# The opening of each layer in another order, the bias in three steps, and the tables in a place of their own

**Trace summary.** One profiled execution on the slowest core, in us unless ns is written; L12 is line 12 of the kernel. 1 busy time (PEld: TensorE's weight loads), 2 busy tenths in 40 slices (PEclk: granted clock), 3 DMA queues, 4 the chain that ended last, 5 costly groups with the idle time before them and its releaser, 6 DMA issues.

```text
span 1828.5 us, 32801 instructions; the slowest of 8 cores (1811.9 to 1828.5 us)
## 1 busy us (share of the span) xinstructions
PE 1605.5 (88%) x11665; PEld 1006.7 (55%) x11724; DVE 1150.0 (63%) x2352; ACT 995.2 (54%) x1794; POOL 620.2 (34%) x823
## 2 busy tenths in 40 slices
PE   1378989869999999999996688898699999999998
PEld 1245666545555555555553355566466665656665
DVE  0246576648873789469821557576599459946972
ACT  1466666546662556347722566665566536735750
POOL 1134343515540455024410324344054224503430
PEclk9789999989999999999997799999899999999999
DMA  9963120239994699638486100000296658657745
GB/s 163 256 127 56 27 46 14 34 50 157 154 146 78 103 155 141 111 53 139 79 148 124 10 1 1 1 1 15 61 152 105 109 118 145 102 99 139 134 81 129
DMA packets 66054, 172.20 MB, mean 94 GB/s; under 512 B 14176, under 2 KB 21348, under 8 KB 64872
## 3 DMA queue, kind: packets, MB, share of 16 engines
q0 software_dynamic: 49312, 142.86, 48.7%
q1 hardware_dynamic: 16584, 27.24, 5.0%
HBM read 301.42 MB, written 11.49 MB: 171 GB/s over the span
## 4 chain that ended last, share of the span: by engine, by line
PE 66%; ACT 9%; DMA 8%; DVE 7%; issue 7%; SPq 1%; POOL 1%; ACTq 0%; DVEq 0%; POOLq 0%
PE ps_qkv L431 21%; PE ps_pv L684 16%; PE ps_scores L431 15%; PE ps_ring L431 10%; DMA sb_OV<-w_ffn_in 3%; DMA sb_OV<-w_ada 2%; ACT sb_OV L801 2%; DMA sb_OV<-lngb 2%; ACT sb_OV L731 1%; DVE sb_OV L1098 1%; ACT sb_OV L749 1%; PE ps_scores L557 1%; DVE sb_OV L1100 1%; DMA sb_OV<-w_ffn_out 1%; DVE sb_OV L1003 1%
## 5 line engine op out<-in xcount | busy, mean ns | idle before, releaser
L431 PE MATMUL ps_qkv<-sb_OV 128*128 128x370 bf16 (+4 forms) x2700 | 477.9, 331 | 26.4 <-DMA sb_OV<-w_ffn_in 9.5
L1256 POOL TENSOR_TENSOR sb_OV<-sb_OV 128x368 bf16<-128x368 f32 (+2 forms) x264 | 260.4, 987 | 497.1 <-ACT sb_OV L868 494.2
L431 PEld LDWEIGHTS ps_qkv<-sb_OV 128*128 128x128 bf16 x2720 | 263.0, 99 | 210.1 <-issue 51.8
L431 PE MATMUL ps_scores<-sb_OV 128*128 128x370 bf16 (+2 forms) x2112 | 363.6, 325 | 0.0
L684 PE MATMUL ps_pv<-sb_OV 128*128 128x368 bf16 (+2 forms) x2112 | 346.3, 326 | 12.2 <-DVE sb_XT L1076 6.2
L431 PE MATMUL ps_ring<-sb_OV 128*128 128x256 bf16 (+2 forms) x2214 | 284.1, 286 | 28.7 <-DVE sb_XT L1064 9.9
L863 ACT ACTIVATE sb_OV<-ps_qkv,sb_small 128x368 f32<-128x368 f32 (+2 forms) x264 | 175.5, 667 | 241.2 <-PE ps_qkv L431 240.6
L684 PEld LDWEIGHTS ps_pv<-sb_OV 128*128 128x128 bf16 x2112 | 207.5, 98 | 148.4 <-issue 18.4
L431 PEld LDWEIGHTS ps_scores<-sb_OV 128*128 128x128 bf16 x2112 | 206.3, 98 | 136.4 <-issue 1.9
L431 PEld LDWEIGHTS ps_ring<-sb_OV 128*128 128x128 bf16 x2216 | 204.6, 100 | 97.3 <-issue 46.7
L863 ACT ACTIVATE sb_OV<-ps_scores,sb_small 128x368 f32<-128x368 f32 (+2 forms) x264 | 175.7, 666 | 75.4 <-PE ps_scores L431 75.3
(11 more groups left out here) (125 smaller groups left out, 1480.0 us busy)
## 6 DMA issues: line engine op xcount, KB each, us to landing
sb_OV<-w_ffn_in POOLq DMA_DIRECT2D x132, 512.0 KB, 7.8
sb_OV<-w_ffn_out POOLq DMA_DIRECT2D x48, 704.0 KB, 9.0
sb_OV<-w_ada POOLq DMA_DIRECT2D x48, 256.0 KB, 6.8
sb_OV<-w_ada POOLq DMA_DIRECT2D x16, 512.0 KB, 5.4
sb_XT<-xT SPq DMA_DIRECT2D x3, 2048.0 KB, 20.9
yT<-sb_XT SPq DMA_DIRECT2D x2, 2944.0 KB, 14.9
sb_OV<-w_ada POOLq DMA_DIRECT2D x4, 1024.0 KB, 25.8
sb_XT<-xT SPq DMA_DIRECT2D x4, 1024.0 KB, 22.1
```

The lines of the kernel that those rows point to most:

```text
L431: ins = e.matmul(out, a, b, start=i == 0, stop=i == len(pairs) - 1)
L1256: e.tensor_tensor(actT[:, f, o:o + B.OW], conv[0][v % NCV][:, 0:B.OW], conv[1][v % NCV][:, 0:B.OW], ALU.mult)._wait_ge(*ACT_SILU.at((A.n, ...
```

**Starting point.**

| | before |
|---|---|
| time, median of 3 runs | 1937.83 us (1827.12 to 2057.27) |
| the profiled execution | 1830.04 us, span 1828.5 us |
| TensorE busy | 1605.5 us (88%) |
| VectorE, ScalarE, GpSimd busy | 1150.0, 995.2, 620.2 us |
| 67.00 to 89.16 us (layer 0's opening) | TensorE busy 8.99 us, granted clock 0.58 |
| 981.60 to 1015.04 us (layer 1's opening) | TensorE busy 11.60 us, granted clock 0.67 |
| layer-norm table of layer 1 | issued 984.78 us, 21.56 us in the chain that ended last |

**Task.**

```python
h = _rmsnorm(x, p['g_attn']) * (1 + sc_a) + sh_a
q, k, v, zu, zv = jnp.split(h @ p['w_in'], IN_SPLITS, axis=-1)
q = _rope(_rmsnorm(q.reshape(b, t, N_HEADS, HEAD_DIM), p['g_q']), pos)
k = _rope(_rmsnorm(k.reshape(b, t, N_KV_HEADS, HEAD_DIM), p['g_k']), pos)
a_out = attend(q, k, v, p['sinks'])
u = jax.nn.gelu(zu)
vg = _layernorm(jax.nn.gelu(zv).reshape(b, t, GMLP_GROUPS, GMLP_GW), p['ln_g'], p['ln_b'])
s_out = _spatial_gate(u, vg, p['w_s'], p['b_s'])   # masked chunk product + bias b_s
x = x + g_a * (jnp.concatenate([a_out, s_out], axis=-1) @ p['w_out'])
```

**Patch.** Four things are edited.

- The opening's list of steps. Block 0's projection and rotary come first (in layer 1 ahead of the gelus), then block 1's projection; a first product of tile 1 (`zv1`) is drawn into the opening; block 1's rotary comes behind its layer norm. The two openings are no longer the same.
- The bias becomes three steps: `wst` (masked weights), `bias` (first small product and the sum), `bz` (second small product and its copy, now behind tile 2's norm).
- The tables move to memory that the down products leave alone. Layer 1's tables are loaded during layer 0's last down products, once the last up product has been consumed.
- GpSimd waits for the layer-norm table only at the first layer norm, not before the first rotary.

```diff
+    def heads_of(B):
+        return [("qn", B, 0), ("rope", B, 0)]
-    steps = gelus(tiles[0]) if l == 1 else front[0] + gelus(tiles[0]) + front[1]
-    for B in blks[0:2]:
-        steps += [("qkv", B, 0), ("ss", B, 0), ("qn", B, 0), ("rope", B, 0)]
-        if B is blks[0]:
-            steps += [("bias", tiles[0], 0)]
-    steps += [("lnst", B, 0) for B in tiles[0].full] + [("lnr", tiles[0], 0)] + [("xh", B, 0) for B in tiles[0].full] + [("tqk", blks[0], 0)]
-    steps += [("sq", tiles[2], 0), ("nrm", tiles[2], 0)]
+    b0, b1, T0, T1 = blks[0], blks[1], tiles[0], tiles[1]
+    zv0, u0, u1 = gelus(T0)
+    zv1 = ("zv", T1.full[0], 0)
+    own = [("qkv", b0, 0), ("ss", b0, 0)] + heads_of(b0)
+    if l == 0:
+        steps = front[0] + [zv0, u0, u1] + front[1] + own + [("lnst", b1, 0), ("wst", T0, 0), zv1, ("qkv", b1, 0)]
+    else:
+        steps = own + [zv0, u0, ("lnst", b1, 0), ("qkv", b1, 0), u1, ("wst", T0, 0), zv1]
+    steps += [("bias", T0, 0), ("lnr", T0, 0), ("ss", b1, 0), ("xh", b1, 0)] + heads_of(b1)
+    steps += [("tqk", b0, 0), ("sq", tiles[2], 0), ("nrm", tiles[2], 0), ("bz", T0, 0)]
...
             gl = gelus(after) if after else []
+            if i == 0:
+                gl = [gl[2], gl[1], gl[3]]
...
         rstd = ca.take([256], F32)
+        lng = ca.take([2, 512], F32)
+        gqk = ca.take([640], F32)
+        cosN = ca.take([20, 16], F32)
+        sinN = ca.take([20, 16], F32)
         late = ca.off
...
-                e.wait_ge(*LNG_IN.at(l))
                 for kind, X, arg in steps:
...
+                        if B.fi == 0:
+                            e.wait_ge(*LNG_IN.at(l))
                         g = gz[B.fi % 2]
...
+            def load_tables(l):
+                e.dma_start(out=cosN, ...).then_inc(*TAB_IN.up((l, "cos"), 16))
+                e.dma_start(out=sinN, ...).then_inc(*TAB_IN.up((l, "sin"), 16))
+                e.dma_start(out=gqk, ...).then_inc(*TAB_IN.up((l, "gqk"), 16))
+            def load_lng(l):
+                e.dma_start(out=lng, ...).then_inc(*LNG_IN.up(l, 16))
...
                 for A in passes:
+                    if A.last and l == 0:
+                        e.wait_ge(*POOL_ACT.at((A.n, 2 * NF - 1)))
+                        e.wait_ge(*PE_MOD.at((1, 47)))
+                        load_tables(1)
+                        load_lng(1)
```

More of the change, by code:

```diff
@@ L304, in build_nc @@
         vf32 = ca.take([128], F32)
-        lng = ca.take([2, 512], F32)
-        gqk = ca.take([640], F32)
         WsT = ca.take([2, 4, 128], BF16)
-        cosN = ca.take([20, 16], F32)
-        sinN = ca.take([20, 16], F32)
         bst = ca.take([4, 6], F32)
@@ L346, in build_nc @@
         conv = [[cb.take([390], F32) for _ in range(NCV)] for _ in range(2)]
+        WA = [cb.take([8, 128], BF16) for _ in range(NWA)]
         assert cb.off >= late
@@ L349, in build_nc @@
         WD = [cb.take([NF, 128], BF16) for _ in range(NWD)]
-        WA = [cb.take([8, 128], BF16) for _ in range(NWA)]
         ccS = cb.take([44, 32], F32)
@@ L529, in attention @@
                         ins.then_inc(*PE_BIAS.up(l))
+                    elif kind == "bz":
                         e.wait_ge(*DVE_BIAS.at(l))
@@ L786, in attention @@
                             *PE_U.at((T.n, arg))).then_inc(*ACT_U.up((T.n, arg)))
-                    elif kind == "bias":
+                    elif kind == "wst":
                         if l == 0:
                             e.activation(small[:, 128:144], small[:, 128:144], AF.Exp)._wait_ge(*C_IN.at("all")).then_inc(*SILU_C.up(1))
+                    elif kind == "bz":
                         e.activation(bz[:, :, :], S[:, :, :], AF.Copy)._wait_ge(*PE_BZ.at(l)).then_inc(*ACT_BZ.up(l))
@@ L971, in attention @@
                             e.scalar_tensor_tensor(WsT[:, i, :, :], msk[:, mi[0], mi[1]:mi[1] + 1, :].to_broadcast([128, 4, 128]), 0.0, heads(wstmp[i], 4, 128), ALU.is_ge, ALU.mult).then_inc(*DVE_WST.up((l, i)))
+                    elif kind == "bias":
                         e.wait_ge(*BST_IN.at(l))
@@ L1298, in _ @@
             e.dma_start(out=idf[:], in_=I["ident"][:, :]).then_inc(*C_IN.up("all", 16))
+            def load_tables(l):
+                e.dma_start(out=cosN, in_=I["cosN"].rearrange("p (b d) -> p b d", d=16)).then_inc(*TAB_IN.up((l, "cos"), 16))
+                e.dma_start(out=sinN, in_=I["sinN"].rearrange("p (b d) -> p b d", d=16)).then_inc(*TAB_IN.up((l, "sin"), 16))
+                e.dma_start(out=gqk, in_=I["gqk"][:, l * 640:(l + 1) * 640]).then_inc(*TAB_IN.up((l, "gqk"), 16))
+            def load_lng(l):
+                e.dma_start(out=lng, in_=I["lngb"][:, l * 1024:(l + 1) * 1024].rearrange("p (a n) -> p a n", a=2)).then_inc(*LNG_IN.up(l, 16))
             def attention(l):
@@ L1307, in attention @@
                 e.dma_start(out=bstage[0:2, :, :], in_=I["bs2"][:, l * 1024:(l + 1) * 1024].rearrange("p (a n) -> p a n", a=2)).then_inc(*BST_IN.up(l, 16))
-                e.dma_start(out=cosN, in_=I["cosN"].rearrange("p (b d) -> p b d", d=16)).then_inc(*TAB_IN.up((l, "cos"), 16))
-                e.dma_start(out=sinN, in_=I["sinN"].rearrange("p (b d) -> p b d", d=16)).then_inc(*TAB_IN.up((l, "sin"), 16))
-                e.dma_start(out=gqk, in_=I["gqk"][:, l * 640:(l + 1) * 640]).then_inc(*TAB_IN.up((l, "gqk"), 16))
                 if l == 0:
+                    load_tables(0)
                     e.wait_ge(*WZV_IN.at(0))
@@ L1315, in attention @@
                     load_x(3, 768, 1024)
-                e.dma_start(out=lng, in_=I["lngb"][:, l * 1024:(l + 1) * 1024].rearrange("p (a n) -> p a n", a=2)).then_inc(*LNG_IN.up(l, 16))
+                if l == 0:
+                    load_lng(0)
                 if l == 0:
```

**Estimate beforehand.** TensorE was taken to bound the kernel (88% of the span), but to wait in the openings. Gains of 19 us (layer 1) and 7 us (layer 0), less 2 us, gave 1827 - 24 = 1803 us, range 1792 to 1818 us (8 in 10).

**Effect.** New time over old: 0.9859, so faster.

The changed kernel takes 1799.8 us (median of 4 runs, 1798.91 to 1801.23). Runs in which one die was held back are left out of the comparison; against the others of before (1824.36 and 1827.12 us) the ratio is 0.9859, 95% interval 0.9835 to 0.9882. That is 1.41%, or 25.7 us of 1825.7 us.

A forecast was written before the change was run, and what follows sets the result against it.

The forecast's parts named there:

- 2 us taken off for the steps behind: Whole kernel: 2 us deducted from the 26 us gain of both openings, for the steps behind them.
- the gain is waiting that disappears: Both openings: no arithmetic is removed, so the gain is TensorE's waits going away, 26 us together.
- the four waits of 12.5 us: Layer 0's opening: TensorE's waits of 3.04 + 1.50 + 1.56 + 6.39 us, of which some 5 us stay.
- the term of 7 us: Layer 0's opening: 7 us gained, as some 5 us of 12.5 us of waits stay.
- layer 1's term of 19 us: Layer 1's opening: 21.3 us of TensorE's waits less 2.5 us left, 19 us gained.
- layer 1's last two waits "hang on one DMA": Layer 1's opening: waits of 9.46 and 6.33 us both hang on the layer-norm table, for which GpSimd idles 20.23 us.
- That waiting would go, and none come back in the blocks that follow: Blocks after both openings: if old waits are only traded for new ones and down weights are held up, about 1835 us.
- the way to end slower: Layer 0's down products: early tables hold up down weights and openings only trade waits, then about 1835 us.
- the bad case: The slower ending, about 1835 us: 7 us of early table traffic holds up down weights, openings only trade waits.
- the likely one: Whole kernel: 26 us gained in the openings, 2 us taken off, likeliest time 1803 us.

**Where the prediction held, and the steps that failed.**

The forecast was 1803 us, with 1792 to 1818 us: 19 us of waiting gone in layer 1's opening and 7 us in layer 0's, 2 us taken off for the steps behind, so 24 us less than an undisturbed 1827 us. Measured were 1799.8 us and a gain of 25.7 us.

**The main cause.** Each opening was held by two things at once, and the change removed both. ScalarE can square block 1's projection only after TensorE has made that projection and GpSimd has cast block 0. In layer 1, counted from the opening's first product on the slowest core of each run:

| kernel | projection ends | cast ends | square starts |
|---|---|---|---|
| before | 17.2 us | 26.5 us | 26.6 us |
| tables early, old order | 17.6 us | 9.8 us | 17.7 us |
| new order, tables late | 6.3 us | 25.3 us | 25.4 us |
| both | 6.3 us | 6.6 us | 6.7 us |

The later of the two decides every time, and what comes behind the square, up to the transposes of block 1, takes nearly the same in all four: 18.3 to 19.4 us (medians of the eight cores). So layer 1's opening went from 46.1 to 36.4 us with the tables alone, to 43.4 us with the order alone, and to 26.5 us with both: 9.6 + 2.7 us alone, 19.6 us together. In layer 0, where moving the wait for the layer-norm table takes the place of the early load, it is 2.8 + 0 us alone and 9.5 us together. Of the 29.1 us gained in the two openings, 15 us are what the parts give singly, and 14 us exist only when both are there.

**The step that failed: "the gain is waiting that disappears".** The forecast added up TensorE's waits and took its clock as it had been before. In layer 0 the four waits of 12.5 us were to shrink to 5 us, and the one that is left is 5.01 us on the slowest core; but the term of 7 us measured 9.5 us. In layer 1 the waits were to shrink from 21.3 to 2.5 us. They shrank only to 4.32 us, as a gelu of the next tile's product, a table load and block 1's own short steps stand before the squares on ScalarE; that is 17 us, and yet 19.6 us were gained. Most of the difference in both is the clock. With the tables early and the old order, block 1's sixteen products take 5.30 us in layer 1 (granted clock 0.50) and 4.81 us in layer 0 (0.57):

```profile
73.25 4.81 PE L432 MATMUL ps_qkv<-sb_OV 128*128 128x512 bf16 x16
```

With the new order as well they take 2.76 us in either (1.00), so 2.5 and 2.1 us less. That layer 1's term of 19 us came out is luck: the wait left was priced 1.8 us too low, and the clock was left out.

**A second step failed: that layer 1's last two waits "hang on one DMA",** the layer-norm table. With the wait for that table moved and the tables still loaded late, GpSimd waits 18.67 us for the q/k gains instead of 20.23 us: in layer 1 it is the early load of all tables that frees the cast. And with the tables early in the old order, TensorE still waits 6.58 us for tile 2's squares (6.33 us before): that wait is ScalarE's chain behind block 1's square, which then stood behind the projection and not behind the table.

**That waiting would go, and none come back in the blocks that follow.** Right, but for the down weights. From the transposes of block 1 in layer 1 to the end it took 799.8 us before and 799.5 us after; between the two openings it took 872.4 and 876.4 us (medians of the eight cores), which is near the 3.6 us that the down weights cost, though the kernels with the early load scatter from 872.3 to 879.9 us there.

**The down weights, forecast as the way to end slower, were half true.** The early tables do delay them. TensorE waited 4.0 us for down weights before, and 7.6 us after (medians of the eight cores). The timeline after shows the two waits in layer 0's last down products, of which the first was 1.61 and the second 4.39 us before:

```profile
939.62 7.44 PE L695 MATMUL ps_pv<-sb_OV 128*128 128x389 bf16 x44 [2.85 <-DMA sb_OV<-w_ffn_out]
...
952.48 16.07 PE L695 MATMUL ps_pv<-sb_OV 128*128 128x389 bf16 x88 [4.54 <-DMA sb_OV<-w_ffn_out]
```

All four kernels that load the tables early wait 5.9 to 7.6 us; the changed kernel with only the load put back to the start of the layer waits 3.9 us. So the early load costs 2 to 3.6 us; it was priced at up to 7 us in the bad case and at no more than the 2 us taken off in the likely one.

**The time.** The openings gave 29.1 us where 26 were forecast, and the down weights took 3.6 us where 2 were taken off: 25.5 us, near the measured 25.7 us. That so little is left of the errors is luck too. With the tables alone, the order alone and the layer-norm wait put back, the same sum gives 10.0, 12.4 and 17.6 us, and 12.3, 13.0 and 21.2 us were measured, each with an interval of about 4 us to either side. One fault lies in how the forecast was put: only a time was named. Set against the median that stands in the table of before, 1937.83 us, it reads as a gain of 7%, which nothing in its sum supports and the ratio 0.9859 refutes. It should have named the ratio, 0.987.

The parts of the order were not all taken apart. With the bias in one place again the openings lose 5.9 us of their gain; what drawing the next tile's product forward is worth was not tried by itself.

**What to carry to other kernels.**

Where an engine that works in order needs two things, look up when each arrives: removing the wait that the trace names gains only the distance to the other one (9.6 of 19.6 us here), and removing the other alone gains next to nothing (2.7 us). A part that measures as worthless alone may be half of a change. And waits are not all that a new order changes: products that follow others at once also ran at the higher clock here (2.76 against 5.30 us). And a load moved to an earlier stage is paid for there: count what shares its path, here 1.15 MB against the down weights for 2 to 3.6 us.

**What the runs showed of the hardware that was not expected.**

TensorE's clock followed the order of the work. The window view of layer 1's opening, from its first product to tile 2's norm (busy time and count of PE, PEld, DVE, ACT and POOL, then granted clock, DMA share, GB/s), before:

```profile
981.81:1015.04 33.23, 11.59 (x73) 6.39 (x74) 7.75 (x20) 9.48 (x18) 8.68 (x24) 0.66 0.88 147
```

and after:

```profile
968.91:982.79 13.88, 9.46 (x74) 5.79 (x76) 7.53 (x22) 8.83 (x18) 6.55 (x20) 0.99 0.85 142
982.79:995.25 12.46, 12.41 (x72) 8.16 (x74) 4.01 (x12) 7.82 (x13) 4.61 (x6) 0.74 1.14 139
```

Before, TensorE had waited 4.01 and 1.50 us with 1 us of work between, and block 1's products then ran at the lower level, 1.2 GHz (granted clock 0.50 from 993.74 to 998.98 us). After, they follow other products directly and run at 2.4 GHz (1.00 from 972.40 to 975.16 us). The one wait that is left, 4.32 us, is followed by a stretch at 0.74, though TensorE is busy all through it: 0.67 up to 992.65 us, then 1.00. The Trainium skill ("TensorE: Matmul & The Clock Gate", What's actually happening) says that the throttled state is the default and that activity releases it. The trace agrees: low behind waits, full at the end of a busy stretch.

The tables and the down weights come from different queues (SyncE issues the first, GpSimd the second), and the second still lost 2 to 3.6 us. The Trainium skill ("DMA: Bandwidth & Descriptors", Queues, rings and completion order) says that each DMA engine takes turns between the queues it has work for, packet by packet; the longer waits (7.6 against 4.0 us) agree with that, but no run here shows the turns themselves.
